# A hybrid decoder layer on eight cores: other first loads, later z and g projections, and gate and up as two units of the order of work

**Profile.** One profiled execution on the slowest core, in us unless ns is written; L12 is line 12 of the kernel. 1 busy time (PEld: TensorE's weight loads), 2 busy tenths in 40 slices (PEclk: granted clock), 3 DMA queues, 4 the chain that ended last, 5 costly groups with the idle time before them and its releaser, 6 DMA issues.

```text
span 1485.3 us, 25359 instructions; the slowest of 8 cores (1466.0 to 1485.3 us)
## 1 busy us (share of the span) xinstructions
PE 1366.9 (92%) x7789; PEld 722.8 (49%) x7789; DVE 866.2 (58%) x1606; ACT 544.8 (37%) x1270; POOL 388.7 (26%) x519
## 2 busy tenths in 40 slices
PE   1899999999789999998989988989999999999994
PEld 0344444344346566665445433444444555665663
DVE  0343454547458767776855665766577554454655
ACT  2401011568343233335656562243423432103024
POOL 0300000201224344443611333445344220000002
PEclk9999999999889999999999998999999999999997
DMA  7845534466768856564466854756574343544613
GB/s 170 210 75 78 87 57 70 73 157 152 165 138 194 216 127 125 119 129 88 90 146 167 181 99 83 143 122 130 104 154 84 61 71 55 110 78 82 119 40 128
DMA packets 107938, 173.62 MB, mean 117 GB/s; under 512 B 26376, under 2 KB 63264, under 8 KB 107808
## 3 DMA queue, kind: packets, MB, share of 16 engines
q0 software_dynamic: 26784, 86.16, 37.1%
q1 hardware_dynamic: 81024, 85.84, 18.8%
HBM read 219.95 MB, written 38.16 MB: 174 GB/s over the span
## 4 chain that ended last, share of the span: by engine, by line
PE 74%; DVE 8%; DMA 6%; issue 5%; ACT 5%; POOL 1%; SPq 1%; DVEq 0%; ACTq 0%; POOLq 0%
PE pd L882 71%; PE pr L882 2%; DVE b_xn L1393 2%; DMA b_x<-xT 2%; DMA zg_t<-b_buf 1%; DVE b_buf L1393 1%; ACT b_buf L1135 1%; DMA b_mixed<-st_ssd 1%; ACT L1135 1%; DVE b_x L1393 1%; DMA xc_t<-b_buf 1%; DVE b_xdt L1390 1%; DVE b_xdtw L1390 1%; DMA qkb_t<-b_buf 1%; ACT b_rstd L1135 1%
## 5 line engine op out<-in xcount | busy, mean ns | idle before, releaser
L882 PE MATMUL pd<-b_xn,b_ring 128*128 128x384 bf16 (+2 forms) x4040 | 786.8, 354 | 48.8 <-DVE b_xn L1393 18.7
L882 PEld LDWEIGHTS pd<-b_xn,b_ring 128*128 128x128 bf16 (+1 forms) x4040 | 396.5, 99 | 414.3 <-issue 87.7
L1135 ACT ACTIVATE b_buf<-pd 128x384 f32<-128x384 f32 (+1 forms) x274 | 147.3, 540 | 532.0 <-PE pd L882 491.1
L882 PE MATMUL pd<-b_gT,b_ring 128*128 128x384 bf16 (+2 forms) x1800 | 336.1, 344 | 5.7 <-DVE b_x L1393 4.5
L1393 DVE SCALAR_TENSOR_TENSOR b_buf<-b_buf,pd 128x384 f32<-128x384 f32 (+1 forms) x220 | 133.4, 607 | 301.0 <-ACT b_buf L1135 300.8
L1660 POOL DMA_DIRECT2D b_ring<-wst x186 | 104.4, 562 | 655.5 <-PE pd L882 612.1
L882 PEld LDWEIGHTS pd<-b_gT,b_ring 128*128 128x128 bf16 x1800 | 173.2, 98 | 153.1 <-issue 9.5
L1393 DVE SCALAR_TENSOR_TENSOR b_x<-pd,b_x 128x384 f32<-128x384 f32 (+2 forms) x328 | 191.0, 596 | 76.4 <-PE pd L882 75.6
L1390 DVE TENSOR_TENSOR b_gT<-b_buf,pd 128x384 bf16<-128x384 f32 (+1 forms) x220 | 133.7, 608 | 54.0 <-PE pd L882 40.8
L1393 DVE SCALAR_TENSOR_TENSOR b_xn<-b_x,b_pv,b_rstd 128x384 bf16<-128x384 f32 (+1 forms) x85 | 74.8, 911 | 35.4 <-ACT b_rstd L1135 35.3
L882 PE MATMUL pd<-b_ring,b_xn 128*128 128x512 bf16 x408 | 95.0, 381 | 0.5 <-DVE b_x L1393 0.5
(11 more groups left out here) (146 smaller groups left out, 1077.0 us busy)
## 6 DMA issues: line engine op xcount, KB each, us to landing
b_ring<-wst POOLq DMA_DIRECT2D x120, 512.0 KB, 7.1
b_ring<-wst POOLq DMA_DIRECT2D x32, 384.0 KB, 5.2
b_ring<-wst POOLq DMA_DIRECT2D x32, 320.0 KB, 4.8
zg_t<-b_buf SPq DMA_DIRECT2D x34, 256.0 KB, 4.0
b_bca<-acum_t SPq DMA_DIRECT2D x17, 512.0 KB, 7.5
b_qkb<-qkb_t SPq DMA_DIRECT2D x17, 384.0 KB, 6.4
b_x<-xT SPq DMA_DIRECT2D x3, 1536.0 KB, 15.5
b_xc<-xc_t SPq DMA_DIRECT2D x17, 256.0 KB, 4.2
```

The costliest lines, as they stand in the source:

```text
L882: return e.matmul(out, lhsT=lhsT, rhs=rhs, start=start, stop=stop)
L1135: return e.activation(out=out, in_=in_, func=func, **kw)
```

**Starting point.**

| What | Value |
|---|---|
| median time | 1490.25 us (1488.53 to 1491.7) |
| profiled execution | 1486.8 us |
| its span, slowest core | 1485.3 us (all cores 1466.0 to 1485.3) |
| granted TensorE clock, by core | 0.978 to 0.986 |
| TensorE busy | 1366.9 us, 92% |
| VectorE, ScalarE, GpSimd busy | 866.2, 544.8, 388.7 us |
| TensorE waits, 0 to 75 us | 17.8 for GpSimd's b_xn, 13.8 for ScalarE's b_xn, 5.3 for VectorE's b_xn |
| first tile of x landed; second tile asked for | 15.9 us; 22.78 us |
| TensorE busy, four stretches of 15 us from 390 to 450 us | 11.08, 11.56, 11.60, 13.76 us |
| TensorE waits, 370 to 440 us | 5.6 for VectorE's b_xn, 5.1 for VectorE's b_buf, 3.1 for ScalarE's b_buf |

**Reference program.**

```python
def _swiglu(x, w_up, w_down):
    gate, up = jnp.split(x @ w_up, 2, axis=-1)
    return (jax.nn.silu(gate) * up) @ w_down

def _layer(x, ...):
    x = x + 0.5 * _swiglu(_rms(x, g_ffn1), w_ffn1_in, w_ffn1_out)
    mix, new_state = _mixer(_rms(x, g_mix), ssd0, conv0, gla0, w_in, ...)
    x = x + mix
    x = x + 0.5 * _swiglu(_rms(x, g_ffn2), w_ffn2_in, w_ffn2_out)
    return x, new_state

def _mixer(h, ...):
    z, xbc, dt, q, k, v, g, gk_lr = _split(h @ w_in, SSD_SPLITS + GLA_SPLITS)
    # xbc: causal convolution of width 4 and silu; SSD over chunks -> y; gated linear attention over chunks -> o
    y = _rms(y * jax.nn.silu(z), g_ssd)
    o = _rms(o, g_gla) * jax.nn.silu(g)
    return jnp.concatenate([y, o], axis=-1) @ w_out, (ssd_new, new_conv, gla_new)
```

**Modification.** It does five things. (1) First loads: the small vector goes ahead of x; the second weight load waits for piece 5 of x instead of piece 7; the second tile of x is asked for once piece 7 has landed instead of when weight block 1 has; weight loads 4 and 5 come in GpSimd's list after the first norm's last product instead of ahead of everything. (2) z and g of chunks 6 and 7 leave the projections and are woven into the next feed-forward block's first units; the loads for chunk 0 and the first sampled states come after these. (3) The end of the half's projections is mixed with the next norm in another order. (4) FA becomes FA (gate) and FU (up), with the same matmuls and evictions, so slots, norms and weight loads may fall between them; the look-ahead count SOON of weight loads grows from 16 to 22 units. (5) A chunk's load waits for the stores up to that chunk's own and not for those of the whole half; the recurrence of half 0 begins after 7 empty slots and not 4, and the empty slot before "mix" of half 1's chunks is gone.

```diff
@@ ffn_units
-                fa = [("FA", f, h, g, m, ti) for m in ms[:HEAD[h]]]
+                fa = [(k, f, h, g, m, ti) for m in ms[:HEAD[h]] for k in ("FA", "FU")]
-                out += ahead(fa, n, 2) if n and n[0][0] == "NS" else weave(fa, n)
+                out += ahead(fa, n, 4) if n and n[0][0] == "NS" else weave(fa, n)
...
-                out.append(("FA", f, h, g, m, ti))
+                out += [("FA", f, h, g, m, ti), ("FU", f, h, g, m, ti)]
@@ proj_units
+LATER = [("TM", 0, w, c) for w in "zg" for c in (6, 7)]
+FIRST_LOADS = [("LD" + w, 0) for w in ("a", "qkb", "xc", "v", "z", "g")] + [("LS", q) for q in range(3)]
...
-    late = [u for u in zg if nxt and u[3] >= 4]
+    late = [u for u in zg if nxt and 4 <= u[3] < 6]
...
-    return out + nxt[2:10] + late[:2] + nxt[11:] + late[2:] + loads
+    return out + nxt[2:6] + late[:1] + nxt[6:10] + nxt[11:] + late[1:]
@@ chunk_slots, rec_slots
-            [("mty", p), ("o4b", p)] + ld("v"), [("mtg", p)] + ld("g")] + ([[]] if p in CHUNKS[1] else []) + [[("mix", p)]]
+            [("mty", p), ("o4b", p)] + ld("v"), [("mtg", p)] + ld("g")] + [[("mix", p)]]
...
-    slots = [[], [], [], []] + sample_slots() if h == 0 else [[]]
+    slots = [[]] * 7 + sample_slots() if h == 0 else [[]]
@@ make_order, spread
-SPACING, SOON = 9000, 16
+SPACING, SOON = 9000, 22
...
+    k = max(j for j, x in enumerate(u) if x[0] in ("FA", "FU") and x[5] == 0 and x[4] < HEAD[1]) + 1
+    u = weave(u[:k], LATER) + FIRST_LOADS + u[k:]
...
-    out = [("WL", s) for s in range(NR)]
+    out = [("WL", s) for s in range(4)]
+    freed[("N2", 0, 0, 0, 7)] = list(range(4, NR))
@@ Plan
-                    self.kinds[(u[1], "a" if u[0] == "AT" else "qkb" if u[0] in ("QK", "GA") else "xc" if u[0] == "XF" else u[2])] = list(self.stores)
+                    kind = "a" if u[0] == "AT" else "qkb" if u[0] in ("QK", "GA") else "xc" if u[0] == "XF" else u[2]
+                    for ch in [u[3]] if u[0] == "TM" else CHUNKS[u[1]]:
+                        self.kinds[(ch, kind)] = list(self.stores)
@@ GpSimd
                     elif s == 1:
-                        at.wait_ge("xk7", 16)
+                        at.wait_ge("xk5", 16)
                     elif s == 4:
                         at.wait_ge("x1", 16)
@@ SyncE
+                e.dma_start(out=pv[:, 0:PV_CW], in_=pvec_d[:, 0:PV_CW]).then_inc(sem["pvg"], 16)
                 for kc in range(8):
                     e.dma_start(out=xT[:, kc, 0:512], in_=xv[:, kc, 0:512]).then_inc(sem["xk%d" % kc], 16)
-                    if kc == 3:
-                        e.dma_start(out=pv[:, 0:PV_CW], in_=pvec_d[:, 0:PV_CW]).then_inc(sem["pvg"], 16)
...
                     if (h, ti) == (0, 1):
-                        at.wait_ge("w1", 16)
+                        at.wait_ge("xk7", 16)
```

More of the change, by code:

```diff
@@ L285, in proj_units @@
     zg = [("TM", h, w, c) for w in "zg" for c in CHUNKS[h]]
-    late = [u for u in zg if nxt and u[3] >= 4]
-    other = [("QK", h, b, ti) for b in (2, 3) for ti in range(nt)] + [u for u in zg if u not in late]
+    late = [u for u in zg if nxt and 4 <= u[3] < 6]
+    other = [("QK", h, b, ti) for b in (2, 3) for ti in range(nt)] + [u for u in zg if u not in late and u not in LATER]
     done = 0
@@ L316, in proj_units @@
         return out
-    loads = [("LD" + w, 0) for w in ("a", "qkb", "xc", "v", "z", "g")] + [("LS", q) for q in range(3)]
-    return out + nxt[2:10] + late[:2] + nxt[11:] + late[2:] + loads
+    return out + nxt[2:6] + late[:1] + nxt[6:10] + nxt[11:] + late[1:]
 def sample_slots():
@@ L361, in cost @@
     k = u[0]
-    if k == "FA":
-        return 16 * TILES[u[2]][u[5]][1]
+    if k in ("FA", "FU"):
+        return 8 * TILES[u[2]][u[5]][1]
     if k == "FB":
@@ L558, in __init__ @@
                 i["xn"] = self.xn[(0 if f == 0 else 2, h, ti)]
-                i["gfree"] = gread
-                base = f * FSLOTS
-                src = base + m + 4 * g
+                src = f * FSLOTS + m + 4 * g
                 i["slot"] = slot((f, h, "A", m), src, 2048)
                 use = [i["slot"]]
-                self.bank_rel += [("dv", c["dv"] + 1), ("dv", c["dv"] + 2)]
+                self.bank_rel.append(("dv", c["dv"] + 1))
                 take(i, "th", TH, ("dv", c["dv"] + 1))
-                take(i, "sc", SC, ("dv", c["dv"] + 2))
-                c["pe"] += 2
+                take(i, "sc", SC, None)
+                c["pe"] += 1
                 c["ac"] += 1
-                c["dv"] += 2
+                c["dv"] += 1
+                for b in cols_of(h, ti):
+                    xread[b] = c["pe"]
+            elif k == "FU":
+                f, h, g, m, ti = u[1:]
+                a = self.at[("FA",) + u[1:]]
+                i["gate"], i["sc"], i["slot"], i["xn"], i["gfree"] = a["dv"] + 1, a["sc"], a["slot"], a["xn"], gread
+                use = [i["slot"]]
+                self.bank_rel.append(("dv", c["dv"] + 1))
+                c["pe"] += 1
+                c["dv"] += 1
+                last[a["sc"][0][0]] = ("dv", c["dv"])
                 for b in cols_of(h, ti):
@@ L909, in FA, with FU, hidden @@
                 def FA(i, f, h, g, m, ti):
+                    hidden(i, h, ti, 0)
+                def FU(i, f, h, g, m, ti):
+                    hidden(i, h, ti, 128)
+                def hidden(i, h, ti, c0):
                     t0, n, gsl, xsl = xtile(h, ti)
                     w = v3(weights(i["slot"]), 8)
[L912 to L917, removed]
+                    b = bank(i["pe"])
+                    for kc in range(8):
+                        at.wait_ge(*i["xn"][kc])
+                        x = mm(b[:, 0:n], w[:, kc, c0:c0 + 128], X[:, kc, xsl], kc == 0, kc == 7)
+                    x.then_inc(sem["pe"], 1)
                 def FB(i, f, h, g, dc, ti):
@@ L1120, in y0 @@
                     yin(0, Rk[3])
-                dense = dict(N1=N1, Y1=Y1, FA=FA, FB=FB, GD=GD, XB=XB, QK=QK, GK=GK, DT=DT, DE=DE, AT=AT, TM=TM, WO=WO)
+                dense = dict(N1=N1, Y1=Y1, FA=FA, FU=FU, FB=FB, GD=GD, XB=XB, QK=QK, GK=GK, DT=DT, DE=DE, AT=AT, TM=TM, WO=WO)
                 rec = dict(gt=gt, xs=xst, y=y, att=att, om=om, mix=mix, om0=om0, SQb=SQb, y0=y0)
@@ L1431, in FA, with FU @@
                     stt(s, buf[i["th"][0][0]][:, 0:n], 1.0, Dk[i["pe"] % 4][:, 0:n], ALU.add, ALU.mult).then_inc(sem["dv"], 1)
-                    at.wait_ge("dv", i["dv"] + 1)
-                    at.wait_ge("pe", max(i["pe"] + 2, i["gfree"]))
-                    tt(gT[:, m - sum(GROUPS[:g]), xsl], s, Dk[(i["pe"] + 1) % 4][:, 0:n], ALU.mult).then_inc(sem["dv"], 1)
+                def FU(i, f, h, g, m, ti):
+                    t0, n, gsl, xsl = xtile(h, ti)
+                    at.wait_ge("dv", i["gate"])
+                    at.wait_ge("pe", max(i["pe"] + 1, i["gfree"]))
+                    tt(gT[:, m - sum(GROUPS[:g]), xsl], buf[i["sc"][0][0]][:, 0:n], Dk[i["pe"] % 4][:, 0:n], ALU.mult).then_inc(sem["dv"], 1)
                 def FB(i, f, h, g, dc, ti):
@@ L1636, in _ @@
                 e.memset(hist, 0.0).then_inc(sem["init"], 1)
-                dense = dict(N2=N2, Y2=Y2, FA=FA, FB=FB, WO=WO, GK=GK, GA=GA, AX=AX, DT=DT, DU=DU, XH=XH, XT=XT)
+                dense = dict(N2=N2, Y2=Y2, FA=FA, FU=FU, FB=FB, WO=WO, GK=GK, GA=GA, AX=AX, DT=DT, DU=DU, XH=XH, XT=XT)
                 rec = dict(gq2=gq2, scm=scm, xd=xd, y=y, y0=y0, att=att, om=om, ssq=ssq, o4b=o4b, mty=mty, mtg=mtg, SQa=SQa, SQb=SQb)
@@ L1820, in stored @@
                 def stored(p, w):
-                    for b, n in enumerate(P.kinds[(0 if p < CHUNKS[1][0] else 1, w)]):
+                    for b, n in enumerate(P.kinds[(p, w)]):
                         at.wait_ge("ob%d" % b, 16 * n)
```

**Forecast.** TensorE is busy 1,366.9 of 1,485.3 us, so only its idle time, mostly at the start and the seam, could be given back. The sum was 1490.25 - 9 - 5 + 0 = about 1476 us, range 1465 to 1485.

**Effect.** The kernel needs nearly the same time, 0.36% less.

The changed kernel takes 1483.24 us (median) against 1488.53 us for the kernel before on the same chip: a ratio of 0.9964, 95% interval 0.9946 to 0.9981, or 5.3 us less where 14 were forecast (1476 us, range 1465 to 1485). Even the fast end of the interval is only 8 us less. The time lies inside the stated range of 1465 to 1485 us, near its slow end. The profiled execution's span is 1481.7 us. TensorE's busy time is as before. In some executions the cores of a die run longer at a lower granted clock; all times compared here are of executions without that, and where the profiled one had it, only the other die's cores (4 to 7) are read.

What follows compares the result with a forecast made beforehand.

Steps and rivals of the forecast that it cites:

- 9 us from the start: Start of the kernel: second tile of x lands 4 to 5 us sooner, 4 to 5 us less work behind the landing.
- 5 from the seam: Between 390 and 450 us: fewer late z and g, later loads and one-chunk store waits return 5 of 12 us or so idle.
- nothing from the rest: Gate and up split worth about nothing; starting the recurrence three slots later costs 1 us at most; summed as 0.
- its x lands 4 to 5 us sooner: At the start, second tile of x, asked for at about 16 us instead of 22.8, lands 4 to 5 us sooner.
- The other 4 to 5 us of that term: At the start, 4 to 5 us less work stands behind the landing of the second tile of x.
- the first link: At the start, TensorE's 17.8 us idle for GpSimd's normalised rows goes; 7 us of work comes earlier, then TensorE waits again.
- Splitting gate and up is worth about nothing: In the feed-forward blocks, splitting gate and up moves chunk work by half a block and is worth about nothing.
- The strongest other way: Moved z and g stores hold gate evictions' buffers; the packed recurrence stalls TensorE at its end: about 1495 us; slower given 0.04.

**Why the prediction was wrong.**

The direction was right, the size was not: 5.3 us less where 14 were forecast. The sum was 9 us from the start, 5 from the seam (the stretch around 400 us where the first half's projections give way to the second half's feed-forward block) and nothing from the rest. Neither 9 nor 5 came, and the gain that was measured came from parts that the sum put at nothing. That the kernel got faster at all is therefore luck as far as the prediction goes: run alone, the start gave 1.2 us and the seam cost 6.3.

**The main cause is the seam.** The prediction had it return 5 us, because ScalarE would no longer wait for buffers that stores of z and g held. Those waits did shrink (5.0 and 6.0 us before, none on the slowest core after). But the four z and g units that were moved behind the start of the next feed-forward block keep four of the six weight buffers occupied with z and g weights until they have run. The next block's third block of weights could only be asked for at 395.1 us, when both z buffers were free, and TensorE stood for 7.4 us until it had landed. With the seam's part alone the kernel took 6.3 us more than the kernel before, with the same wait (8.2 us). With the seam's part undone and all else kept, the kernel took 13.1 us less than the kernel before instead of 5.3. With the moved units left in place but given the next block's own weights (so chunks 6 and 7 got wrong z and g), the wait vanished and the kernel took 16.5 us less: holding the ring costs some 11 us in the full change. Whether moving the units out of the projections is worth anything by itself stays open: 16.5 against 13.1 us would be 3, but their intervals overlap. The prediction never asked which buffers the moved work reads.

**The step "its x lands 4 to 5 us sooner" failed.** On the average of the 8 cores the request went out 6.8 us sooner and the tile landed 1.3 us sooner, at 35.6 us against 36.9; on the slowest core of each execution it landed at 37.1 against 36.8, since the transfer took 19.8 us against 14.0. From 16 to 37 us the DMA moved 176 GB/s against 175 before. The prediction had itself said that the same bytes must still pass, and gave the earlier request 4 to 5 us all the same. With the first loads alone the kernel took 1.2 us less, within its uncertainty, instead of 9. The Trainium skill, page "DMA: Bandwidth & Descriptors", section "Issuing engines are not separate DMA queues", says that transfers issued by different engines run on the same 16 DMA engines. The trace agrees: SyncE's tile and GpSimd's weight loads together kept to one rate, 176 and 175 GB/s, whether the tile was asked for at 17.2 or at 22.8 us.

The other 4 to 5 us of that term, less work left to stand behind the landing, didn't come either. From the landing to TensorE's free run on the second tile it took 25.0 us before and 24.5 after (mean of the cores). What was right is the first link: the 17.8 us wait for GpSimd went, and came back as 11.2 us behind full banks, as forecast. In TensorE's order of work the start is worth 2 us.

**"Splitting gate and up is worth about nothing" failed, and one part was not priced at all.** Gate and up of a feed-forward unit were made two units in the order of work, so that others may fall between them. The split (with the longer look-ahead for weight loads and the wider norm gap that come with it) took 6.3 us off alone, 4.3 of them between 628 and 693 us, where 3.0 us of TensorE's waits for VectorE's pieces of the recurrence went. Taking out the empty slot before each mix of the second half's chunks, which the prediction passed over, took 9.5 us off alone: before, each mix fell beside the next chunk's transposes and TensorE waited eight times for ScalarE to empty the bank, 7.4 us in all. These two are what made the kernel faster in spite of the seam. The parts alone make -1.2, +6.3, -6.3 and -9.5, or -10.7 us, and the whole gave -5.3; the three without the seam make -17.0, and together gave -13.1. These gaps are about as large as the uncertainty of such a sum. If they are real, it is because the same waits between chunks are hit by more than one part: with the split alone the waits for the mix grew to 12.9 us, and in the full change they are gone.

**The strongest other way had the wrong mechanism.** It feared 1495 us, because the moved units' stores would hold buffers that gate evictions need. Such waits of ScalarE came to at most 3.9 us on a core in the kernel after, where they had been 11.5 to 17.9. What it had right is that the moved units could cost more than they return: the buffers that they held were those of the weights.

Still open is a stretch of the first half's recurrence, 474 to 549 us in the kernel before, in which the sampled states stream through. Measured between the same two matmuls it takes 75.0 us before (mean of the cores), 79.1 in the full change, 79.4 with the seam alone and 79.2 with the weights freed, but 74.8 with the split alone and 75.1 with the seam undone. So 4 us go there wherever the seam's part is in. Of these, 2 are waits of TensorE for ScalarE's copies (`b_mixed`, 2.5 us against 0.5); the rest is matmuls at a lower granted clock (0.95 to 1.00 on the cores of the full change, 1.00 before). With the first loads alone it took 77.8 us, but the one kernel whose order is unchanged up to there took 77.1 (cores 4 to 7), so that loss isn't shown. Earlier loads did not cure it (79.7 us). Whether the seven empty slots or the pace of the state transfers decide it was not tried.

**What to carry to other kernels.**

When work is moved later, list every buffer that it reads as well as those that it writes: a ring of weights that serves two stages makes the old stage's last unit the gate of the new stage's first loads. A request sent earlier helps only where the queue it joins has room; compare the rate over the whole stretch before and the bytes that must pass. And price each small edit of a schedule: taking out one empty slot per chunk was worth 9.5 us here, the whole change 5.3.

**What the runs showed that was not expected.**

A wait cost more than its own length here, since the granted clock fell with it. TensorE stood 7.4 us for a weight, and the 16 matmuls that followed took 4.86 us where they take 2.76 without the wait; the granted clock from 390 to 405 us was 0.81.

The empty slot's 9.5 us are not the sum of the waits that one sees first. Eight waits of 0.9 us for the mix went, and with them 3.5 and 3.2 us for two other tiles of the recurrence, while 6.4 us came for a third; the balance of all TensorE's waits in that part is 7.9 us.

And the slowest core of one execution is a poor match for the slowest core of another: by these two the second tile landed 0.25 us later, by the average of all eight it landed 1.3 us sooner.
